# The last tile of a feed-forward stage finished inside the next stage's first step

## The chip, the cores and the metric

The kernel is one program on the 8 cores of one Trainium2 chip. Each core computes its own share of the batch with its own copy of the inputs; no data passes between cores. The metric is the device time in microseconds of the slowest core.

A core has TensorE (PE in the rows: matmuls and transposes through matmul), VectorE (DVE), ScalarE (ACT), GpSimd (POOL), SyncE (SP, which only issues transfers) and 16 DMA engines. The engines run their own instruction streams and meet by semaphores.

## The reference

One layer of an encoder, post-norm, on 17 tiles of 128 rows per core (16 tiles of one prompt sequence, one tile with 4 x 32 rows of sample sequences):

```python
x = post_norm(x, swiglu(modulate(x, sh1, sc1), f1_gate, f1_up, f1_down), 1.0 + gt1, 0.5, ln1_g, ln1_b)
h = modulate(x, sh2, sc2)
rq, rk, rv, rg, aq, ak, av, iq, ik, iw = mixer_inputs(h, pos, w_in)     # h @ w_in, 4168 columns, rotary
# retention heads and attention over selected keys -> mixed
x = post_norm(x, jnp.einsum('btm,md->btd', mixed, w_out), 1.0 + gt2, 1.0, ln2_g, ln2_b)
x = post_norm(x, swiglu(modulate(x, sh3, sc3), f2_gate, f2_up, f2_down), 1.0 + gt3, 0.5, ln3_g, ln3_b)
```

`post_norm(x, out, gate, w, g, b)` is `layer_norm(ALPHA * x + w * gate * out) * g + b`. The change is at the border between the first line and the next two.

## The kernel before

There are four stages, each written in its own function and closed by a fence: the first feed-forward (`ffn_stage(c, 1)`), the projections with retention (`second_stage`), the attention (`third_stage`), and the second feed-forward (`ffn_stage(c, 2)`). Each function writes out five engine programs that walk one hand-written list of steps; the list sets the order on every engine, and the semaphore waits are written by hand.

`fence` (L172 to L183) writes, on every engine, one wait for the last value of each semaphore that the stage used, one after another, in the order in which the semaphores were first named. An engine starts the next stage only when it has walked through all of them. After the first feed-forward there are 70 waits, the same for each engine. `u_xs0`, the store of the last tile's rows, is the 15th of them, so 55 stand behind it. A few semaphores are kept out of the fence because their work belongs to the next stage already: the loads of the first five groups of projection weights (`sw_w0` to `sw_w4`) and of the first two normalised tiles (`b_nb0`, `b_nb1`).

The end of the first feed-forward is the list of steps ("d", 9) to ("d", 16), one for each tile of the second block. In step i:

- TensorE: 44 matmuls of 128 x 512 (L729) into two banks `pY`, after VectorE has emptied the banks of tile i-1 (semaphore `u_ye`).
- VectorE: two products with the gate from `pY` into `T` (L594), residual `ALPHA*x + T` (L598, waits for the transfer `XR` of the residual rows), statistics (L602 to L608), and, after GpSimd's power of -0.5, the shift (L622, in `turn`).
- GpSimd: power (L467), then `affine`: two passes of 128 x 1024 in float32 (L412, L414), whose second writes `XO` (semaphore `u_x`).
- ScalarE: `normalise`, one scaled pass (L520) and one cast into `NB` (L527).
- SyncE: load of the next `XR` (L380, 512 KB), store of `NB` (L388) and of `XO` (L391). At step ("d", 12) it also loads the normalised tiles 0 and 1 back into `NBI` (L785), ahead of its `XR`.

GpSimd issues one 1 MB piece of projection weights (L461) in each of the steps 9 to 13.

The second stage begins, for tile t = 0, with ("x", 0): 8 transposes of `NBI[0]` into the bank `TX` (L939) and two modulating passes on VectorE (L1116, L1118) into `XM`. Then come nine groups ("g", 0, 0) to ("g", 0, 8), each 8 matmuls (L953). Groups 5 to 8 use the weights `WI`, which GpSimd issues as its first work of the stage (L1192, with three loads of cached keys, L1188, between them); they lie where the feed-forward's down weights `WD` lay. Groups 0 and 1 (retention queries and keys) are turned by VectorE (L1130 to L1132) with a table `TAB`, which SyncE loads (L927), and put together by GpSimd (L1202, L1203). ScalarE takes the others out of their banks. Group 7 is followed by six small GpSimd operations (L1236 to L1242).

## Time and profile before

| what | value |
|---|---|
| runs of the kernel | 2153.53, 2159.82, 2159.83 us (median 2159.82) |
| the profiled execution, its own time | 2150.51 us |
| span of the slowest core (3) in it | 2149.2 us; the cores lie between 2125.9 and 2149.2 |
| TensorE busy, slowest core | 85% of the span |
| VectorE, ScalarE, GpSimd busy | 44%, 43%, 39% |
| border between first and second stage, core 3 | about 587 to 642 us |

The span runs from the first to the last instruction of a core; the execution's own time is 1.3 us longer. Times below are microseconds from the start of the span of core 3, unless another core is named. The rows give for each instruction or group its start, its duration and, in brackets, how long the engine had been idle and what ended that.

### The profile page before, as it was taken

Reading aid. Unit: us, or ns where it says so; the run is one execution under the profiler, and the core shown is the slowest. Engines: PE = TensorE matmul, PEld = TensorE weight load, DVE = VectorE, ACT = ScalarE, POOL = GpSimd, SP = SyncE. Lnnn points to the kernel's source line nnn. Section 1 sums busy time; section 2 is a strip of 40 time slices with the busy share of each in tenths; the row PEclk is TensorE's granted clock in tenths of the full one; section 3 lists DMA queues with packets and bytes.
Section 4 is the critical chain, followed back from the end, with each engine's and each line's share of the span. In section 5 each row is a group of like instructions: output and inputs, shape, how many; then the busy total and the mean of one; then the engine's idle time right before and its main releaser. Section 6 shows DMA issues by size and latency. Waiting matters only on the chain.

```text
span 2149.2 us, 41842 instructions; the slowest of 8 cores (2125.9 to 2149.2 us)
## 1 busy us (share of the span) xinstructions
PE 1823.6 (85%) x13091; PEld 899.2 (42%) x13091; DVE 955.8 (44%) x1658; ACT 916.5 (43%) x1579; POOL 843.6 (39%) x1228
## 2 busy tenths in 40 slices
PE   3999999999839989994768877877776999999996
PEld 2545444444315555551225433333333554444442
DVE  1212353112414545443896656787553222541244
ACT  2221342111214544543897788898853112321111
POOL 2001253112436657673454444565652101540025
PEclk9999999999969999996978889899898999999998
DMA  9786546884666998887737711111156565344212
GB/s 156 142 141 97 101 142 133 145 150 109 186 143 167 202 217 191 184 153 172 175 59 149 146 60 46 53 50 48 61 135 169 95 121 98 123 116 73 47 40 98
DMA packets 215073, 262.91 MB, mean 122 GB/s; under 512 B 119871, under 2 KB 148292, under 8 KB 213582
## 3 DMA queue, kind: packets, MB, share of 16 engines
q0 software_dynamic: 54896, 112.75, 32.4%
q1 hardware_dynamic: 159966, 147.48, 23.2%
q8 instruction: 115, 1.88, 0.4%
q14 instruction: 96, 0.79, 0.1%
HBM read 302.65 MB, written 76.56 MB: 176 GB/s over the span
## 4 chain that ended last, share of the span: by engine, by line
PE 56%; DMA 10%; POOL 8%; issue 8%; ACT 7%; DVE 6%; SPq 5%; DVEq 0%; ACTq 0%; POOLq 0%
PE p_pA L677 15%; PE p_pB L683 15%; PE p_pY L729 8%; PE p_Gb L953 7%; DMA s_BIG<-f1gu 2%; DMA ct_scratch<-s_PO 2%; PE p_P L1732 2%; SPq L1662 2%; PE p_Yc L1680 2%; POOL s_XO L414 2%; ACT s_E L1825 2%; DMA s_XR<-xin 2%; POOL s_T L412 2%; DMA s_WI<-w_inP 1%; ACT s_JA L1818 1%
## 5 line engine op out<-in xcount | busy, mean ns | idle before, releaser
L578 DVE TENSOR_TENSOR s_H<-s_S,p_pB 128x512 bf16<-128x512 f32 (+1 forms) x220 | 133.4, 608 | 535.5 <-PE p_pB L683 519.5
L511 ACT ACTIVATE s_S<-p_pA 128x512 f32<-128x512 f32 (+1 forms) x220 | 117.2, 534 | 525.8 <-PE p_pA L677 524.0
L729 PE MATMUL p_pY<-s_WD,s_H 128*128 128x512 bf16 x1496 | 330.0, 382 | 9.9 <-DVE s_T L594 6.1
L729 PEld LDWEIGHTS p_pY<-s_WD,s_H 128*128 128x128 bf16 x1496 | 145.9, 98 | 186.2 <-issue 17.4
L1818 ACT ACTIVATE s_JA<-s_I,s_BS 128x2080 bf16<-128x2080 f32 (+14 forms) x142 | 200.3, 1410 | 48.9 <-POOL s_BS L1999 44.0
L1890 DVE TENSOR_SCALAR_CACHE_REDUCE s_JD<-s_I,s_BS 128x1664 bf16<-128x1664 f32 (+14 forms) x128 | 188.2, 1470 | 64.4 <-POOL s_BS L1999 60.6
L677 PE MATMUL p_pA<-s_BIG 128*128 128x512 bf16 (+1 forms) x880 | 185.8, 355 | 11.4 <-DMA s_BIG<-f1gu 4.9
L677 PE MATMUL p_pA<-s_xmT,s_RB 128*128 128x512 bf16 (+1 forms) x880 | 181.4, 349 | 5.1 <-ACT s_xmT L488 3.1
L683 PE MATMUL p_pB<-s_BIG 128*128 128x512 bf16 (+1 forms) x880 | 182.7, 351 | 0.0
L683 PE MATMUL p_pB<-s_xmT,s_RB 128*128 128x512 bf16 (+1 forms) x880 | 179.9, 347 | 0.0
L1825 ACT ACTIVATE s_E<-p_P 128x512 bf16<-128x512 f32 x306 | 164.8, 598 | 33.4 <-PE p_P L1736 24.8
L953 PE MATMUL p_Gb<-s_BIG,s_XMb 128*128 128x512 bf16 x680 | 162.1, 390 | 2.9 <-DVE s_XMb L1118 2.9
L1732 PE MATMUL p_P<-s_NB,s_M 128*128 128x512 bf16 x272 | 92.9, 427 | 59.8 <-ACT s_E L1825 45.9
L520 ACT ACTIVATE s_T<-s_T,s_mv 128x1024 f32<-128x1024 f32 x34 | 42.2, 1241 | 231.6 <-DVE s_mv L622 231.6
L1999 POOL TENSOR_SCALAR s_BS<-s_BS,s_HK 128x1 f32<-128x1 f32 x270 | 109.7, 406 | 47.0 <-POOL s_BS L1990 23.9
L399 POOL DMA_DIRECT2D s_BIG<-f1gu x44 | 23.5, 534 | 265.1 <-PE p_pB L683 134.6
L399 POOL DMA_DIRECT2D s_RB<-f2gu x40 | 21.5, 538 | 258.7 <-PE p_pB L683 257.4
L1680 PE MATMUL p_Yc<-s_R,s_DIAG 128*128 128x512 bf16 (+4 forms) x360 | 111.0, 400 | 14.1 <-DVE s_I L1964 10.6
L677 PEld LDWEIGHTS p_pA<-s_BIG 128*128 128x128 bf16 x880 | 78.8, 99 | 94.1 <-issue 18.8
L953 PE MATMUL p_Gb<-s_WI,s_XMb 128*128 128x512 bf16 (+1 forms) x544 | 109.0, 350 | 10.5 <-DMA s_WI<-w_inP 7.4
L1862 DVE TENSOR_SCALAR s_R<-p_P 128x512 bf16<-128x512 f32 (+4 forms) x159 | 91.4, 600 | 58.9 <-PE p_P L1699 42.3
L683 PEld LDWEIGHTS p_pB<-s_BIG 128*128 128x128 bf16 x880 | 80.8, 99 | 86.8 <-issue 6.5
(220 smaller groups left out, 2851.7 us busy)
## 6 DMA issues: line engine op xcount, KB each, us to landing
s_BIG<-f1gu POOLq DMA_DIRECT2D x44, 512.0 KB, 7.1
s_RB<-f2gu POOLq DMA_DIRECT2D x44, 512.0 KB, 5.5
s_BIG<-w_condP POOLq DMA_DIRECT2D x34, 512.0 KB, 8.4
ct_scratch<-s_PO SPq DMA_DIRECT2D x40, 256.0 KB, 5.5
s_XR<-xin SPq DMA_DIRECT2D x17, 512.0 KB, 6.5
n_scratch<-s_NB SPq DMA_DIRECT2D x34, 256.0 KB, 2.2
xs_scratch<-s_XO SPq DMA_DIRECT2D x17, 512.0 KB, 3.2
s_TAB<-k_rtab SPq DMA_DIRECT2D x17, 512.0 KB, 7.8
```

The costliest lines, as they stand in the source:

```text
L511: e.activation(out=S[m % 2][:, 0:sn], in_=pA[m % 2][:, 0:sn], func=AF.Silu).then_inc(*hit(s + "_s", m))
L578: e.tensor_tensor(out=H[:, st[2], s0:s0 + sn], in0=S[m % 2][:, 0:sn], in1=pB[m % 2][:, 0:sn], op=ALU.mult).then_inc(*hit(s + "_h", m))
L677: ins = e.matmul(pA[m % 2][:, 0:sn], lhsT=w[:, 0, kc, :], rhs=xmT[:, kc, s0:s0 + sn], start=(kc == 0), stop=(kc == 7))
L683: ins = e.matmul(pB[m % 2][:, 0:sn], lhsT=w[:, 1, kc, :], rhs=xmT[:, kc, s0:s0 + sn], start=(kc == 0), stop=(kc == 7))
L729: ins = e.matmul(pY[half][:, :], lhsT=H[:, f, l0:l0 + 128], rhs=WD[:, f, half * 512:(half + 1) * 512], start=(f == 0), stop=(f == NFC - 1))
L953: ins = e.matmul(G[m % 3][:, 0:n], lhsT=XM[t % 2][:, kc, :], rhs=WI[g][:, kc, :], start=(kc == 0), stop=(kc == 7))
L1680: ins = e.matmul(Y[:, 0:n], lhsT=DIAG[rank[t] % 2][:, 2 * i + par, :], rhs=R[x % 3][:, par, 0:n], start=(i == 0 and par == 0), stop=(i == ...
L1732: e.matmul(P[:, two[par], :], lhsT=mask, rhs=NB4[:].rearrange("p a b -> p (a b)"), start=True, stop=True)
L1818: e.activation(out=JA[:, 0:nk], in_=I[r % NI][:, 0:nk], func=AF.Sign, scale=-1.0, bias=BS[r % NI][:, 3:4], accum_out=BS[r % NI][:, 4:5]).t ...
L1825: e.activation(out=E[g % 4][:, 4 * par:4 * par + 4, :], in_=P[:, banks["Q", g][par], :].rearrange("p (b n) -> p b n", n=128), func=AF.Exp, ...
L1890: e.tensor_scalar(out=JD[:, 0:nk], in0=I[r % NI][:, 0:nk], scalar1=BS[r % NI][:, 3:4], scalar2=None, op0=ALU.is_gt, op1=ALU.add, accum_out ...
L1999: e.tensor_scalar(out=dst, in0=bs[:, 8:9], scalar1=hk[:, sub:sub + 1], scalar2=bs[:, 3:4], op0=ALU.subtract, op1=ALU.add).then_inc(*hit("c ...
```

## The change

The feed-forward's last tile (16) keeps its 44 matmuls in the first stage, but everything behind them moves into the second: the gate products of VectorE (`late_gated`) stand ahead of its first step, the residual and statistics (`late_rest`) ahead of ("g", 0, 2), GpSimd's power (`late_root`) and the affine passes of tile 15 ahead of ("g", 0, 2) and those of tile 16 ahead of ("g", 0, 8), ScalarE's `late_act` ahead of ("g", 0, 6). SyncE's stores of tile 15 follow the loads of the small constants, those of tile 16 follow the stores of step ("g", 0, 8). The 16 semaphores of that work (`LATE`) leave the fence, which then has 54 waits, with `u_y` (TensorE's down products) as the 47th.

The second stage's first input is made ahead of the fence: TensorE transposes `NBI[0]` just before its last 44 matmuls, and VectorE modulates it behind the statistics of tile 15. Its table `TAB[0]` (512 KB) is loaded by SyncE at step ("d", 12), between the two `NBI` loads and `XR`. Buffers change places so that nothing of the late work lies under what the second stage writes first.

```diff
@@ sp of ffn_stage
                             normalised(c, e, j)
+                        e.wait_ge(*at(s + "_tr", 16))
+                        e.dma_start(out=first_table(c), in_=A["rtab"][0]).then_inc(*hit("b_tab0", 0, 16))
...
-                    if t >= 1:
+                    if t >= 1 and (which == 2 or t < 16):
                         store(e, t - 1)
-            store(e, 16)
+            if which == 2:
+                store(e, 16)
@@ pe of ffn_stage
+                    if i == 16 and which == 1:
+                        first = pA[0][:, :].bitcast(BF16).rearrange("p (k n) -> p k n", n=128)
+                        e.wait_ge(*at("b_nb0", 0))
+                        for q in range(8):
+                            ins = e.transpose(first[:, q, :], c.NBI[0][:, q * 128:(q + 1) * 128], c.identb[:])
+                        ins.then_inc(*hit("b_xt", 0))
@@ dve of ffn_stage
+        def first_input(e):
+            first = pA[0][:, :].bitcast(BF16).rearrange("p (k n) -> p k n", n=128)
+            e.wait_ge(*at("b_xt", 0))
...
+            e.tensor_tensor(out=XF[:], in0=first, in1=columns(c.XG[:], 0), op=ALU.mult).then_inc(*hit("b_xf", 0))
+            e.wait_ge(*own("b_xf"))
+            e.tensor_tensor(out=first_columns(c), in0=XF[:], in1=columns(c.XH[:], 0), op=ALU.add).then_inc(*hit("b_xm", 0))
@@ sp of second_stage
-            load(e, 0)
             load(e, 1)
...
+            c.late_sp(e, 15)
...
+                    if t == 0:
+                        c.late_sp(e, 16)
@@ pe of second_stage
+                    if (t, g) == (0, 2):
+                        e.wait_ge(*at("u_ye", (16, 0)))
@@ act of second_stage
+            e.wait_ge(*at("u_ye", (16, 1)))
             for st in order:
                 k = st[0]
+                if st == ("g", 0, 6):
+                    c.late_act(e)
@@ dve of second_stage
+            c.late_gated(e)
             for st in order:
                 k = st[0]
+                if st == ("g", 0, 2):
+                    c.late_rest(e)
@@ pool of second_stage
+                if st == ("g", 0, 2):
+                    c.late_root(e)
+                    c.late_affine(e, 15)
+                    e.wait_ge(*at("u_ye", (16, 1)))
+                if st == ("g", 0, 8):
+                    c.late_affine(e, 16)
```

GpSimd from the end of the feed-forward into the second stage, before. `s_XO` is the result of the affine passes, `s_WI` the weights of groups 5 to 8, `s_PK` cached keys.

```order
L467 TENSOR_TENSOR s_mv<-s_mv,s_half 128x1
L412 TENSOR_TENSOR s_T<-s_T,s_LNG 128x1024
L414 TENSOR_TENSOR s_XO<-s_T,s_LNB 128x1024
L1192 DMA s_WI<-w_inP 128x4096 x2
L1188 DMA s_PK<-ck 128x2x512
L1192 DMA s_WI<-w_inS 128x1088
L1188 DMA s_PK<-ck 128x2x512
L1192 DMA s_WI<-w_inP 128x4096
L1188 DMA s_PK<-ck 128x2x512
L1202 TENSOR_TENSOR s_QKb<-s_Q_0 128x4x64
```

The same place after, up to the first operation behind group 7 (L423 is the power, L432 and L434 the affine passes, L1275 and L1271 the loads, L1291 and L1292 what GpSimd does for groups 0 and 1).

```order
L423 TENSOR_TENSOR s_mv<-s_mv,s_half 128x1
L1275 DMA s_WI<-w_inP 128x4096 x2
L1271 DMA s_PK<-ck 128x2x512
L1275 DMA s_WI<-w_inS 128x1088
L1271 DMA s_PK<-ck 128x2x512
L1275 DMA s_WI<-w_inP 128x4096
L1271 DMA s_PK<-ck 128x2x512
L1291 TENSOR_TENSOR s_QKb<-s_Q_0 128x4x64
L1292 TENSOR_TENSOR s_QKb<-s_Q_0 128x4x64
L1291 TENSOR_TENSOR s_QKb<-s_Q_1 128x4x64
L1292 TENSOR_TENSOR s_QKb<-s_Q_1 128x4x64
L423 TENSOR_TENSOR s_mv<-s_mv,s_half 128x1
```

Two pairs of affine passes and one power have gone from ahead of the weight loads to behind the work of groups 0 and 1; the weight loads now follow the power of tile 15 directly.

SyncE around step ("d", 12), before: the store of tile 10's rows, the two `NBI` loads, `XR` of tile 12, the stores of tile 11.

```order
L391 DMA xs_scratch<-s_XO 128x1024
L785 DMA s_NBI<-n_scratch 128x1024 x2
L380 DMA s_XR<-xin 128x1024
L388 DMA n_scratch<-s_NB 128x1024
L391 DMA xs_scratch<-s_XO 128x1024
```

After, with `s_XB` as the place that holds the table:

```order
L407 DMA xs_scratch<-s_XO 128x1024
L849 DMA s_NBI<-n_scratch 128x1024 x2
L387 DMA s_XB<-k_rtab 128x1024
L395 DMA s_XR<-xin 128x1024
L404 DMA n_scratch<-s_NB 128x1024
L407 DMA xs_scratch<-s_XO 128x1024
```

One load of 512 KB stands between the `NBI` loads and `XR` of tile 12.

TensorE at the border, before: 352 matmuls of eight tiles, the transposes, and then groups 0 to 4.

```order
L729 MATMUL p_pY<-s_WD,s_H 128x512 x352
L939 MATMUL p_TX<-s_identb,s_NBI 128x128 x8
L953 MATMUL p_Gb<-s_BIG,s_XMb 128x512 x40
L961 MATMUL p_TQ<-s_identb,s_QKb 128x128 x8
L953 MATMUL p_Gb<-s_WI,s_XMb 128x512 x8
```

After:

```order
L778 MATMUL p_pY<-s_WD,s_H 128x512 x308
L760 MATMUL p_pA<-s_identb,s_NBI 128x128 x8
L778 MATMUL p_pY<-s_WD,s_H 128x512 x44
L1027 MATMUL p_Gb<-s_BIG,s_XB 128x512 x40
L1035 MATMUL p_TQ<-s_identb,s_QKb 128x128 x8
```

The 8 transposes moved ahead of the last tile's 44 matmuls, and groups 0 to 4 follow those directly.

## Rows read from the trace of the kernel before

**Rows 1.** Spans and mean granted TensorE clock, cores 3 and 6.

```profile
core 3: 2149.2 us, clock 0.929
core 6: 2148.2 us, clock 0.927
```

**Rows 2.** Timeline of core 3, last down product to the second stage's first instructions.

```profile
577.50 9.66 PE L729 MATMUL p_pY<-s_WD,s_H 128*128 128x512 bf16 x44 [0.39 <-DVE s_T L594]
587.27 0.69 DVE L594 TENSOR_TENSOR s_T<-p_pY,s_GB 128x512 f32<-128x512 f32 x1 [1.46 <-PE p_pY L729]
...
608.90 1.15 POOL L1192 DMA_DIRECT2D s_WI<-w_inP  x2 [6.90 <-issue]
...
611.10 1.01 PE L939 MATMUL p_TX<-s_identb,s_NBI 128*128 128x128 bf16 x8 [23.93 <-issue]
```

**Rows 3.** Chain that ended last, core 3: start, duration, what.

```profile
602.07 2.84 DMA xs_scratch<-s_XO
...
612.09 30.06 DMA s_WI<-w_inP
```

**Rows 4.** Timeline of core 3, groups of step 0 on TensorE, then the next step.

```profile
615.02 11.51 PE L953 MATMUL p_Gb<-s_BIG,s_XMb 128*128 128x512 bf16 x40 [2.91 <-DVE s_XMb L1118]
...
630.47 1.89 PE L953 MATMUL p_Gb<-s_WI,s_XMb 128*128 128x512 bf16 x8 [1.32 <-DMA s_WI<-w_inP]
...
635.68 0.63 PE L953 MATMUL p_Gb<-s_WI,s_XMb 128*128 128x136 bf16 x8 [3.10 <-DMA s_WI<-w_inS]
...
642.39 3.57 PE L953 MATMUL p_Gb<-s_WI,s_XMb 128*128 128x512 bf16 x8 [6.08 <-DMA s_WI<-w_inP]
...
651.01 0.73 POOL L1202 TENSOR_TENSOR s_QKb<-s_Q 128x256 bf16<-128x256 f32 x1 [10.42 <-PE p_UPb L996]
```

**Rows 5.** Busy time of PE, PEld, DVE, ACT, POOL; granted clock, DMA share, GB/s.

```profile
608.90:642.20 33.30, 17.89 (x92) 8.48 (x92) 8.29 (x11) 4.20 (x8) 10.78 (x17) 0.76 0.98 190
648.00:960.00 312.00, 288.18 (x2169) 164.68 (x2167) 159.28 (x350) 153.36 (x247) 208.29 (x280) 0.98 0.87 192
534.00:548.00 14.00, 11.62 (x48) 4.82 (x46) 4.39 (x9) 2.29 (x2) 5.11 (x5) 0.88 0.95 256
```

**Rows 6.** Timeline of core 3, SyncE's issues and what waits for XR, tiles 12 to 14.

```profile
534.44 0.32 SPq L391 DMA_DIRECT2D xs_scratch<-s_XO  x1
534.85 1.32 SPq L785 DMA_DIRECT2D s_NBI<-n_scratch  x2
...
547.95 2.20 DVE L598 SCALAR_TENSOR_TENSOR s_T<-s_XR,s_T 128x1024 f32<-128x1024 f32 x1 [5.25 <-DMA s_XR<-xin]
549.14 0.32 SPq L391 DMA_DIRECT2D xs_scratch<-s_XO  x1
...
560.50 1.42 DVE L598 SCALAR_TENSOR_TENSOR s_T<-s_XR,s_T 128x1024 f32<-128x1024 f32 x1 [6.04 <-DMA s_XR<-xin]
560.91 0.32 SPq L391 DMA_DIRECT2D xs_scratch<-s_XO  x1
...
571.90 1.77 DVE L598 SCALAR_TENSOR_TENSOR s_T<-s_XR,s_T 128x1024 f32<-128x1024 f32 x1 [5.68 <-DMA s_XR<-xin]
```

**Rows 7.** Timeline of core 3, one VectorE pass alone and beside GpSimd's passes.

```profile
578.13 1.23 DVE L598 SCALAR_TENSOR_TENSOR s_T<-s_XR,s_T 128x1024 f32<-128x1024 f32 x1 [0.17 <-DVE s_T L594]
...
581.99 2.35 POOL L414 TENSOR_TENSOR s_XO<-s_T,s_LNB 128x1024 f32<-128x1024 f32 x1
...
587.94 2.34 POOL L412 TENSOR_TENSOR s_T<-s_T,s_LNG 128x1024 f32<-128x1024 f32 x1 [3.10 <-ACT s_NB L527]
588.93 2.43 DVE L598 SCALAR_TENSOR_TENSOR s_T<-s_XR,s_T 128x1024 f32<-128x1024 f32 x1 [0.97 <-DMA s_XR<-xin]
```

**Rows 8.** Timeline of core 6, last down product and first weight load.

```profile
579.89 11.08 PE L729 MATMUL p_pY<-s_WD,s_H 128*128 128x512 bf16 x44 [3.71 <-DVE s_T L594]
611.26 1.15 POOL L1192 DMA_DIRECT2D s_WI<-w_inP  x2 [6.88 <-issue]
```

**Rows 9.** Who waited for whom, core 3, 648 to 965 us (total, times, longest).

```profile
ACT s_PO L1098 <- DMA ct_scratch<-s_PO: 20.2, 4, 6.4
```

More of the change, by code:

```diff
@@ L305, in ffn_stage @@
         NB = [sb("NB%d" % i, [128, D], BF16) for i in range(2 if which == 1 else 0)]
-        XB = [sb("XB%d" % i, [128, D], BF16) for i in range(3)]
-        XF = sb("XF", [128, 8, 128])
+        XB = [c.XB[:, i, :] for i in range(3)] if which == 1 else [sb("XB%d" % i, [128, D], BF16)[:] for i in range(3)]
+        XF = c.XF if which == 1 else sb("XF", [128, 8, 128])
         c5 = sb("c5", [128, 8, 5])
@@ L403, in xload, with root @@
             e.dma_start(out=dst, in_=rows_of(x_bf, tile[t])).then_inc(*hit(name, t, 16))
+        def root(e, i):
+            e.wait_ge(*at(s + "_var", i))
+            e.tensor_tensor(out=mv[i % 2][:, 2:3], in0=mv[i % 2][:, 2:3], in1=c.half[:], op=ALU.pow).then_inc(*hit(s + "_root", i))
         def affine(e, i):
@@ L465, in pool @@
                         e.wait_ge(*own(s + "_eps"))
-                    e.wait_ge(*at(s + "_var", i))
-                    e.tensor_tensor(out=mv[i % 2][:, 2:3], in0=mv[i % 2][:, 2:3], in1=c.half[:], op=ALU.pow).then_inc(*hit(s + "_root", i))
-                    affine(e, i)
+                    if which == 2 or i < 16:
+                        root(e, i)
+                    if which == 2 or i < 15:
+                        affine(e, i)
         def act(e):
@@ L513, in act @@
                     normalise(e, st[1] - 9)
-                elif st[0] == "d" and st[1] >= 8:
+                elif st[0] == "d" and st[1] >= 8 and (which == 2 or st[1] < 16):
                     normalise(e, st[1])
@@ L589, in dve @@
                         e.wait_ge(*at("c_x", 15 + i))
+                    if which == 1 and i == 16:
+                        continue
                     if i >= 2:
                         e.wait_ge(*at(s + "_x", i - 2))
-                    for half in range(2):
-                        e.wait_ge(*at(s + "_y", (i, half)))
-                        e.tensor_tensor(out=T_[:, half * 512:(half + 1) * 512], in0=pY[half][:, :],
-                                        in1=GB[:, kind, half * 512:(half + 1) * 512], op=ALU.mult).then_inc(*hit(s + "_ye", (i, half)))
@@ L596, in dve @@
-                    e.wait_ge(*own(s + "_ye"))
-                    e.wait_ge(*at(s + "_xr%d" % (i % 2), i))
-                    e.scalar_tensor_tensor(out=T_[:], in0=XR[i % 2][:], scalar=ALPHA, in1=T_[:], op0=ALU.mult,
-                                           op1=ALU.add).then_inc(*hit(s + "_res", i))
-                    e.wait_ge(*own(s + "_res"))
-                    for half in range(2):
-                        e.bn_stats(out=st2[:, half, :], in_=T_[:, half * 512:(half + 1) * 512]).then_inc(*hit(s + "_n1"))
@@ new lines, in dve, with gated @@
+                    if which == 1 and i == 15:
+                        first_input(e)
+                    turn(e, i)
+        def gated(e, i):
+            T_ = T[i % 2]
+            kind = 0 if tile[i] < 16 else 1
+            for half in range(2):
+                if which == 2 or i < 16:
+                    e.wait_ge(*at(s + "_y", (i, half)))
+                e.tensor_tensor(out=T_[:, half * 512:(half + 1) * 512], in0=pY[half][:, :],
+                                in1=GB[:, kind, half * 512:(half + 1) * 512], op=ALU.mult).then_inc(*hit(s + "_ye", (i, half)))
@@ new lines, in rest @@
+        def rest(e, i):
+            T_, st2, mv_ = T[i % 2], st_[i % 2], mv[i % 2]
+            e.wait_ge(*own(s + "_ye"))
+            e.wait_ge(*at(s + "_xr%d" % (i % 2), i))
+            e.scalar_tensor_tensor(out=T_[:], in0=XR[i % 2][:], scalar=ALPHA, in1=T_[:], op0=ALU.mult,
+                                   op1=ALU.add).then_inc(*hit(s + "_res", i))
+            e.wait_ge(*own(s + "_res"))
+            for half in range(2):
+                e.bn_stats(out=st2[:, half, :], in_=T_[:, half * 512:(half + 1) * 512]).then_inc(*hit(s + "_n1"))
+            e.wait_ge(*own(s + "_n1"))
+            if i >= 2:
+                e.wait_ge(*at(s + "_n", i - 2))
+            e.bn_aggr(out=mv_[:, 0:2], in_=st2[:].rearrange("p a b -> p (a b)")).then_inc(*hit(s + "_n1"))
+            e.wait_ge(*own(s + "_n1"))
+            e.tensor_scalar_add(out=mv_[:, 2:3], in0=mv_[:, 1:2], scalar1=LN_EPS).then_inc(*hit(s + "_var", i))
@@ L731, in pe, with late_gated, late_rest @@
                         ins.then_inc(*hit(s + "_y", (i, half)))
+        def late_gated(e):
+            e.wait_ge(*at(s + "_x", 14))
+            gated(e, 16)
+        def late_rest(e):
+            rest(e, 16)
+            turn(e, 16)
         sp(nc.sync)
@@ L737, in ffn_stage @@
         pool(nc.gpsimd)
-        fence(c, keep=["sw_w%d" % g for g in range(5)] + ["b_nb0", "b_nb1"] if which == 1 else ())
+        if which == 1:
+            c.late_sp = store
+            c.late_act = lambda e: normalise(e, 16)
+            c.late_gated = late_gated
+            c.late_rest = late_rest
+            c.late_root = lambda e: root(e, 16)
+            c.late_affine = affine
+        fence(c, keep=["sw_w%d" % g for g in range(5)] + ["b_nb0", "b_nb1", "b_tab0", "b_xt", "b_xf", "b_xm"] + LATE if which == 1 else ())
 def second_order():
@@ L1247, in pool @@
                     e.dma_start(out=c.CVS[b][q * 512:(q + 1) * 512, :], in_=A["cv"][b][q * 512:(q + 1) * 512, :]).then_inc(*hit("sw_cv", (b, q), 16))
+            for j in range(2):
+                e.wait_ge(*at("u_ns%d" % j, 16 - j))
             for r in range(2):
```

63 lines of the change are left out of this document (38 added, 25 removed).

## The prediction

> **What bounds the kernel now.** I began with the spans of the cores [rows 1]: core 3 ends last, core 6 is 1.0 us behind it, so both must get faster. The timeline at the border shows the place. TensorE's last down product ends at 577.50 + 9.66 = 587.16, and its next instruction, the transposes of the second stage, starts at 611.10 after 23.93 us idle [rows 2]. The reader is to see there that nothing in between belongs to TensorE: what runs is the tail of tile 16. The chain of waits names its end: the store of that tile, issued at 602.07, lands 2.84 later, at 604.91 [rows 3], and only then do the 55 waits of the fence behind it let GpSimd issue the first `WI` load at 608.90 and TensorE begin at 611.10 [rows 2].
>
> But TensorE's start isn't what ends step 0. The chain goes through a load of `WI`, from 612.09 to 642.15 [rows 3], and TensorE waits for weights before group 6 (1.32 us), group 7 (3.10) and group 8 (6.08, starting at 642.39) [rows 4]. In this stretch the DMA engines are busy 98% of the time at 190 GB/s [rows 5]. So step 0 ends when the weight loads end, and they end some 33.3 us after GpSimd issues the first: 642.15 - 608.90 = 33.25. What the change is worth is how much earlier that issue stands, less what is added to the transfers ahead of it and beside it.
>
> Ahead of it, the down products are themselves paced by transfers. VectorE waits 5.25, 6.04 and 5.68 us for the residual rows `XR` of tiles 12, 13 and 14 [rows 6]. Tile 14 is handed on through tile 15 to the last product, which waits for VectorE [rows 2]. A transfer put ahead of `XR` of tile 12 is therefore on the path.
>
> **The change, part by part, on core 3.**
>
> 1. *The last tile's tail leaves the border.* From the last product's end to GpSimd's first `WI` issue it takes 608.90 - 587.16 = 21.74 us now. After, it takes a semaphore and the rest of the fence: VectorE started 0.11 us behind the product (587.27) [rows 2], then 7 waits are left behind `u_y`. GpSimd's walk through 55 waits and the start of its queue took 608.90 - 604.91 = 3.99. By count alone 7 waits are 0.5; I add 0.6 that doesn't shrink with the count (an estimate), so 0.1 + 0.5 + 0.6 = 1.2. Bounds 0.6 and 4.1. Taken out: 21.74 - 1.2 = 20.5.
>
> 2. *The table ahead of `XR` of tile 12.* 512 KB more on SyncE's queue. The trace has a twin: the two `NBI` loads, also 512 KB, stand ahead of the same `XR`, and ahead of no other. From the store of the rows to VectorE's use of `XR` it takes 547.95 - 534.44 = 13.51 with them, and 560.50 - 549.14 = 11.36 and 571.90 - 560.91 = 10.99 without [rows 6]. So 512 KB cost 2.15 to 2.5; I take 2.3. The lower bound is nothing (the engines are at 95% there [rows 5], but a gap may take some of it), the upper is the 512 KB at half of the 256 GB/s of that stretch, 4.1. Each step behind it hangs on the one before, so nothing gives it back. By the Trainium skill, DMA: Bandwidth & Descriptors, section Queues, rings and completion order, each DMA engine takes turns between the queues that have work for it; SyncE's queue would then get half of the engines as long as the weight load beside it lasts, and the term would be the upper bound rather than the twin's price. The sum goes by the twin.
>
> 3. *The transposes ahead of the last product.* 8 of them took 1.01 at half clock [rows 2]. TensorE idles 0.39 before that product anyway, so I take 0.3; bounds 0 and 1.0. On core 6 the idle time there is 3.71 [rows 8], and they are free.
>
> 4. *Modulation of the first tile on VectorE.* Two passes over 128 x 1024, at 1.23 each when alone [rows 7], behind tile 15's statistics. TensorE's last product waits for none of it. GpSimd's affine passes of tile 14 lie beside it and end at 584.34. A VectorE pass that met such a pass took 2.43 instead of 1.23: it started at 588.93, with GpSimd's running until 590.28 [rows 7]. By the Trainium skill, SBUF — State Buffer, section SBUF: two separate sides, the two engines hold a shared pair of ports in turn and the loser waits for the whole instruction; 590.28 + 1.23 = 591.51 against the measured 591.36, so the trace agrees. Priced by the rows, the new passes may delay GpSimd by 1.23 to 2.4 in all; it has from 584.3 to 589.8 before `u_y` comes, so zero. Without that cover it would be up to 2.4.
>
> 5. *TensorE.* It has the fence to walk itself after its last product. Before, its 55 waits took 611.10 - 604.91 = 6.2; 54 now, so about 6.1. With the product's end at 587.16 + 2.3 + 0.3 = 589.8 it starts group 0 at 595.9. Groups 0 to 4 take 11.5 with a cold start (the clock is 0.76 over the stretch, a mix of the two levels) [rows 4, 5], the next two reach their wait for group 6's weights 630.47 - 1.32 - 615.02 = 14.1 behind group 0, at 610.0. The weights of group 6 would be there at 630.47 - 608.90 = 21.6 behind the issue at 591.0, 612.6. So TensorE is ready first, by 2.6, and neither its clock nor the wait for VectorE's gate products (2 x 0.69, done by about 592) costs anything.
>
> 6. *The late work inside step 0.* GpSimd's `affine` of tile 15 (2 x 2.35 [rows 7]) and a small power must fit between groups 1 and 7. Group 7's weights come 26.8 behind the first issue, at 617.8; GpSimd begins the late work when VectorE has turned group 1 and done the residual: 595.9, two fifths of 11.5, and some 7 for the passes of the two engines in turn, so about 608 by estimate, and ends at 613. `affine` of tile 16 follows group 7's six small operations (some 4, an estimate), from about 622 to 627; its next work is 651.01 - 642.39 = 8.6 behind the start of group 8 [rows 4], so at 634. Zero both times, with 4.8 and 7 of cover. SyncE waits for `XO` of tile 15 until 613 with the loads of tile 2 queued behind it; they are needed in step 1, after 630. Zero.
>
> 7. *Transfers beside the weights.* The table of tile 0 (0.5 MB) leaves the stretch, the two stores of tile 15 (0.25 and 0.5 MB) enter it: 0.25 MB more at 190 GB/s, 1.3. Bounds 0 and 3.9 (0.75 MB, all ahead). The two stores of tile 16 (0.75 MB) fall into step 1, in a stretch with DMA at 87% and TensorE at 288 of 312 [rows 5]; bounds 0 and 3.9, I take 0.5, near nothing, since TensorE is the nearer bound there.
>
> Sum on core 3: 20.5 - 2.3 - 0.3 - 1.3 - 0.5 = 16.1. Core 6 has 611.26 - 590.97 = 20.3 where core 3 has 21.74, and no term 3: 20.3 - 1.2 - 2.3 - 1.3 - 0.5 = 15.0. Core 3 would end at 2133.1, core 6 at 2133.2: a gain of 16.0 on the slowest. The profiled execution would go from 2150.5 to 2134.5. It is 9.3 under the median of the runs shown, 2159.8, which becomes 2143.8. I predict 2144.
>
> **The rivals.**
>
> *The transfers take more of it.* The upper bounds of terms 2 and 7 together: 20.5 - 4.1 - 0.3 - 3.9 - 3.9 = 8.3, or about 2151. For it: the engines are nearly full in all three stretches. Against: the twin, and that the third stretch is TensorE's.
>
> *Nearly all of it stays.* Terms 2, 3 and 7 at nothing: 20.5, or 2139. For it: the transfers are at 95%, not 100%; the weight loads may take turns in a way that lets them end first.
>
> *The stages behind absorb it.* The slowest core is then set by something behind step 0 whose time doesn't move. For it: cores differ by 23 us in span. Against: no engine waits for another core, and each core's later stages hang on its own second stage by the fence. The gain would be under 6.5.
>
> *Slower, by the stores in the second stage.* ScalarE waits there 4 times, 20.2 us in all, for the store that frees `PO` [rows 9], and TensorE waits behind it for its bank. If the 0.75 MB more, and a stage without its slack at the start, made these stores late in every step, the waits would have to grow by the whole 16 before the change costs anything and by 22.5 for slower by over 0.3%, from 20.2 to 43: 2166. Against: the stores of tile 16 are there in one step of 17.
>
> *It doesn't do what it says.* If one more semaphore of the late work were left in the fence, the border would stay near 24 us and only the table's 2.3 would be new: 2162. The 16 names cover all that the late work signals, so I give it next to nothing.
>
> **How the numbers follow.** The forecast (gain of 12 to 20) gets 0.62, the transfers 0.17, nearly all 0.08, the absorbed gain 0.08, slower 0.04, the last 0.01. A measurement of this kernel can tell about 0.3%, 6.5 us. Faster by more: the first three, 0.87; within it: absorbed and the last, 0.09; slower 0.04. The range takes in the first three cases: at the top the transfer rival and 2 us, 2153; at the bottom the fastest run shown, 2153.5, less 20.5, so 2133.
>
> **What the profile after would show.** Right: about 6 us instead of 24 idle on TensorE between the last down product and group 0; the first `WI` load issued 1.2 us behind the product; 13.5 + 2.3 from the store to `XR` of tile 12; the last weights landing 33 to 36 us behind the first issue; the affine passes of tiles 15 and 16 between groups. Wrong: group 0 waiting for anything but the fence, group 2 waiting for `u_ye`, GpSimd still in `affine` when group 7 or step 1 needs it, the last down product later than 590 on core 3, or longer waits for `PO` in step 1 and later.

## The result, and the profile after

The changed kernel takes 2142.48 us (median of 11 runs), the kernel before 2159.82 (median of 11). The ratio is 0.9929, 95% interval 0.9912 to 0.9946: 15.3 us faster, with 11.7 to 19.0 as the interval. In some executions of any version the cores of one die show a lower granted clock and take longer; the ratio leaves these out (hence 15.3 and not the 17.3 between the medians), and as the profile of e8, in the table below, is one of them, its stretches are those of cores 4 to 7. The prediction was 16.0 (2144). The profiled execution took 2137.83; its slowest core is again core 3, now 12.7 us shorter than in [rows 1]. The columns are those of the rows ahead.

```profile
core 3: 2136.5 us, clock 0.929
...
core 6: 2116.1 us, clock 0.935
```

First the border, timeline of core 3, which answers to [rows 2] and [rows 4]. Line numbers are those of the changed kernel: L778 is the down product, L1275 the `WI` loads, L1027 the projection groups.

```profile
588.75 11.00 PE L778 MATMUL p_pY<-s_WD,s_H 128*128 128x512 bf16 x44 [2.76 <-DVE s_T L625]
...
600.83 1.15 POOL L1275 DMA_DIRECT2D s_WI<-w_inP  x2 [3.77 <-issue]
...
601.77 8.79 PE L1027 MATMUL p_Gb<-s_BIG,s_XB 128*128 128x512 bf16 x40 [2.02 <-issue]
...
613.97 1.89 PE L1027 MATMUL p_Gb<-s_WI,s_XB 128*128 128x512 bf16 x8 [2.96 <-DMA s_WI<-w_inP]
...
622.10 3.57 PE L1027 MATMUL p_Gb<-s_WI,s_XB 128*128 128x512 bf16 x8 [5.80 <-DMA s_WI<-w_inP]
...
626.92 0.63 PE L1027 MATMUL p_Gb<-s_WI,s_XB 128*128 128x136 bf16 x8 [0.99 <-DMA s_WI<-w_inS]
...
636.12 3.44 PE L1027 MATMUL p_Gb<-s_WI,s_XB 128*128 128x512 bf16 x8 [8.56 <-DMA s_WI<-w_inP]
```

The product ends at 599.75 and the first weight load is issued 1.08 behind it, where it was 21.74. TensorE idles 2.02 instead of 23.93, and then waits for weights: 2.96 before group 5, which did not wait before, 5.80 before group 6, 0.99 before group 7 and 8.56 before group 8. Group 8 starts 35.29 behind the first issue (33.49 before). Groups 0 to 4 take 8.79, not 11.51. The chain of core 3 again ends in the last load of `WI`, with the tail gone ahead of it:

```profile
589.76 10.00 PE p_pY L778 x42
...
599.78 0.02 POOLq L182
599.80 0.04 issue
...
600.15 0.02 POOLq L182
600.17 0.04 issue
600.21 0.02 POOLq L182
600.23 0.60 issue
600.83 1.15 POOL s_WI L1275 x2
...
604.01 31.77 DMA s_WI<-w_inP
```

Eight waits of the fence, 0.06 apart, then 0.60 to the issue, then the last weight load. Next SyncE's queue at tile 12, which answers to [rows 6]; L387 is the early table:

```profile
539.53 0.32 SPq L407 DMA_DIRECT2D xs_scratch<-s_XO  x1
539.94 1.17 SPq L849 DMA_DIRECT2D s_NBI<-n_scratch  x2
541.20 1.20 SPq L387 DMA_DIRECT2D s_XB<-k_rtab  x1
542.49 0.41 SPq L395 DMA_DIRECT2D s_XR<-xin  x1
...
557.34 1.23 DVE L632 SCALAR_TENSOR_TENSOR s_T<-s_XR,s_T 128x1024 f32<-128x1024 f32 x1 [7.77 <-DMA s_XR<-xin]
```

From the store to the use of `XR` it is 17.81 on this core, 13.51 before. One core in one execution is not enough to size such a term, so the stretches are given as means of the eight cores. All of them stand in one table, for the two kernels, each profiled twice, and for the experiments of the next section. Each ratio is to the kernel before on the same chip, but not all versions ran on one chip.

| kernel | store to XR, tile 12 | step 9 to first WI issue | WI issue to group 0 | WI issue to group 8 | step 9 to group 8 | ratio (95%) |
|---|---|---|---|---|---|---|
| before | 14.8 | 108.9 | 6.11 | 32.9 | 141.8 | 1 |
| e11: before again | 15.2 | 109.6 | 6.12 | 32.8 | 142.3 | 1 |
| changed | 17.3 | 91.3 | 0.94 | 35.0 | 126.3 | 0.9929 (0.9912 to 0.9946) |
| e0: changed again | 17.7 | 92.7 | 0.93 | 35.8 | 128.5 | 0.9927 (0.9900 to 0.9954) |
| e1: late tail only | 15.1 | 89.4 | 4.61 | 33.2 | 122.6 | 0.9919 (0.9882 to 0.9957) |
| e9: early tile only | 17.3 | 112.5 | 2.29 | 31.4 | 143.8 | 1.0001 (0.9987 to 1.0015) |
| e2: table behind XR 16 | 15.0 | 89.6 | 0.92 | 33.3 | 122.9 | 0.9915 (0.9888 to 0.9943) |
| e3: stores of 15 later | 17.3 | 92.0 | 0.92 | 31.8 | 123.7 | 0.9927 (0.9907 to 0.9947) |
| e4: XR a step earlier | 5.6 | 87.1 | 0.92 | 33.2 | 120.3 | 0.9904 (0.9873 to 0.9935) |
| e5: keys behind weights | 17.0 | 91.8 | 0.93 | 28.3 | 120.1 | 0.9904 (0.9887 to 0.9921) |
| e8: e2, e4, e5 together | 5.6 | 82.5 | 0.46 | 25.4 | 107.9 | 0.9878 (0.9863 to 0.9893) |
| e10: e8 and e3 | 5.6 | 81.0 | 0.81 | 27.4 | 108.4 | 0.9867 (0.9841 to 0.9893) |
| e13: e10 again | 5.6 | 82.5 | 0.81 | 28.2 | 110.7 | 0.9848 (0.9817 to 0.9878) |
| e12: e10, no early tile | 5.7 | 84.2 | 4.52 | 27.9 | 112.1 | 0.9839 (0.9809 to 0.9869) |

Times are us. "Step 9" is the start of the first down product of the second block; group 8 is the last of step 0 to wait for weights, so the sixth column, which is the third and the fifth together, holds all that the change touches. Against 142.1 for the kernel before it falls by 15.8 in the changed kernel and 13.6 in the repeat; the ratios say 15.3 and 15.8. So the gain arises there. Whether the stages behind give a little of it back is open: from group 8 to the end it is, in the mean of the cores, 1499.9 in the changed kernel against 1497.5 and 1501.1 in the two profiles of the kernel before, and 1507.7 in e0, whose chip is also slower for the kernel before, by about 10 us.

Two more pieces. The first tile's passes beside GpSimd's on core 3 (timeline; L650 and L652 the new passes, L432 and L434 `affine` of tile 14, L423 the power of tile 15), to be held against [rows 7]:

```profile
592.79 1.23 DVE L650 TENSOR_TENSOR s_XF<-p_pA,s_XGi 128x1024 f32<-128x1024 bf16 x1 [0.16 <-issue]
593.22 2.34 POOL L434 TENSOR_TENSOR s_XO<-s_T,s_LNB 128x1024 f32<-128x1024 f32 x1
594.12 2.53 DVE L652 TENSOR_TENSOR s_XB<-s_XF,s_XHi 128x1024 bf16<-128x1024 f32 x1
595.52 1.54 POOL L423 TENSOR_TENSOR s_mv<-s_mv,s_half 128x1 f32<-128x1 f32 x1
```

And the late work inside step 0 on GpSimd (`affine` of tile 15, then of tile 16, and its next work), with the stage behind (as [rows 5]) and the waits for `PO` (as [rows 9]):

```profile
610.69 2.33 POOL L432 TENSOR_TENSOR s_T<-s_T,s_LNG 128x1024 f32<-128x1024 f32 x1
...
613.16 2.34 POOL L434 TENSOR_TENSOR s_XO<-s_T,s_LNB 128x1024 f32<-128x1024 f32 x1
...
634.27 2.34 POOL L434 TENSOR_TENSOR s_XO<-s_T,s_LNB 128x1024 f32<-128x1024 f32 x1
...
643.60 0.73 POOL L1291 TENSOR_TENSOR s_QKb<-s_Q 128x256 bf16<-128x256 f32 x1 [6.99 <-PE p_UPb L1072]
```

```profile
648.00:960.00 312.00, 288.56 (x2215) 165.35 (x2213) 156.05 (x338) 157.75 (x257) 215.04 (x286) 0.99 0.87 191
```

```profile
ACT s_PO L1177 <- DMA ct_scratch<-s_PO: 17.6, 4, 5.7
```

### The profile page after: what moved, and what is told of

It reads as the page before. It is cut to its first block, busy times and chain, and to the rows that moved or that the text cites. A ratio compares the mean times of both kernels' runs of the same rounds, so it can differ in the third digit from the quotient of the medians.

```text
span 2136.5 us, 41853 instructions; the slowest of 8 cores (2116.1 to 2136.5 us)
## 1 busy us (share of the span) xinstructions
PE 1828.0 (86%) x13091; PEld 897.8 (42%) x13091; DVE 954.8 (45%) x1658; ACT 917.1 (43%) x1579; POOL 843.3 (39%) x1228
## 4 chain that ended last, share of the span: by engine, by line
PE 57%; DMA 9%; issue 9%; POOL 8%; ACT 7%; DVE 6%; SPq 3%; DVEq 0%; ACTq 0%; POOLq 0%
PE p_pA L720 15%; PE p_pB L726 15%; PE p_pY L778 9%; PE p_Gb L1027 7%; DMA s_XR<-xin 2%; DMA s_BIG<-f1gu 2%; ACT s_JA L1909 2%; DMA ct_scratch<-s_PO 2%; PE p_Yc L1771 2%; PE p_P L1823 2%; DMA s_WI<-w_inP 1%; ACT s_E L1916 1%; DVE s_JD L1981 1%; POOL s_XO L434 1%; SPq L1753 1%
## 5 line engine op out<-in xcount | busy, mean ns | idle before, releaser
L778 PE MATMUL p_pY<-s_WD,s_H 128*128 128x512 bf16 x1496 | 332.2, 383 | 15.3 <-DVE s_T L625 11.5
L778 PEld LDWEIGHTS p_pY<-s_WD,s_H 128*128 128x128 bf16 x1496 | 146.4, 99 | 193.0 <-issue 25.3
L720 PEld LDWEIGHTS p_pA<-s_xmT,s_RB 128*128 128x128 bf16 x880 | 79.7, 98 | 88.8 <-issue 7.6
L1902 ACT ACTIVATE s_R<-p_P 128x512 bf16<-128x512 f32 (+4 forms) x201 | 98.8, 539 | 39.2 <-PE p_P L1790 23.1
```

The costliest lines, as they stand in the source:

```text
L720: ins = e.matmul(pA[m % 2][:, 0:sn], lhsT=w[:, 0, kc, :], rhs=xmT[:, kc, s0:s0 + sn], start=(kc == 0), stop=(kc == 7))
L778: ins = e.matmul(pY[half][:, :], lhsT=H[:, f, l0:l0 + 128], rhs=WD[:, f, half * 512:(half + 1) * 512], start=(f == 0), stop=(f == NFC - 1))
```

## The experiments

The theory is the sum of the prediction: the gain is the tail out of the way of the first weight load; the early tile adds a table to the down products and gives nothing in the measured time. The rivals tried against it: the early tile is a part of the gain; the transfers put elsewhere cost nothing, or far more.

**e0 and e11, the two kernels again.**

> The changed kernel itself, on the chip of the next three, so that they can be set against it as well as against the kernel before. Theory (border 20.4 us gained, 2.4 given back by the table ahead of XR of tile 12, 2 by slower weight loads): ratio 0.993. Rival (the stages behind got slower too, by some 2.6 us as the two profiles have it on the mean of the cores): the same ratio, but the stretch from the third stage's first transfer to the end again 2 to 3 us longer than in the kernel before; by the theory that difference is chance and goes to within 1 us or turns round.

> The kernel before, profiled once more: how far the stretches of one and the same program lie apart from execution to execution. If by 3 us or less for the mean of the eight cores up to the third stage, the differences between the versions' stretches can be read; if by 5 or more, only the timed ratios tell.

The ratio is as expected. The other question of e0 stays open, as said above, since its chip is another one than e11's. The stretches of one program lie 0.5 apart (before) and 2.2 apart (changed) in the sixth column. Differences of 3 us in the table can be read; smaller ones can't.

**e1 and e9, one half each.** e1 has only the late tail: the table's load, the transposes and the modulation of the first tile go back to the second stage.

```diff
-                        e.wait_ge(*at(s + "_tr", 16))
-                        e.dma_start(out=first_table(c), in_=A["rtab"][0]).then_inc(*hit("b_tab0", 0, 16))
...
-                    if which == 1 and i == 15:
-                        first_input(e)
...
-                    if i == 16 and which == 1:
-                        first = pA[0][:, :].bitcast(BF16).rearrange("p (k n) -> p k n", n=128)
...
         def sp(e):
+            load(e, 0)
             load(e, 1)
...
```

> Only the tail is late; table, transposes and modulation of the first tile stand in the second stage again. Theory (step 0 ends with its weight loads, so an early first input is worth nothing, and the table ahead of XR costs 2.4 us): 1 to 2.5 us faster than the changed kernel; down products as long as in the kernel before (87.9 us from step 9 to the last product, mean of the cores), group 0 some 5 us later after the border than in the changed kernel, group 8 no later behind the first weight issue than 35 us. Rival (TensorE's start decides): 2 to 4 us slower than the changed kernel.

e9 has only the early tile; the tail is written ahead of the fence again, and the fence waits for it.

```diff
...
+            store(nc.sync, 15)
+            store(nc.sync, 16)
+            normalise(nc.scalar, 16)
+            late_gated(nc.vector)
+            late_rest(nc.vector)
+            affine(nc.gpsimd, 15)
+            root(nc.gpsimd, 16)
+            affine(nc.gpsimd, 16)
-        fence(c, keep=["sw_w%d" % g for g in range(5)] + ["b_nb0", "b_nb1", "b_tab0", "b_xt", "b_xf", "b_xm"] + LATE if which == 1 else ())
+        fence(c, keep=["sw_w%d" % g for g in range(5)] + ["b_nb0", "b_nb1", "b_tab0", "b_xt", "b_xf", "b_xm"] if which == 1 else ())
...
```

> The other half alone: the first tile of the projections is loaded, transposed and modulated ahead of the last down product and its table comes early, as in the changed kernel, but the whole tail of tiles 15 and 16 (store, normalise, root, affine, gated product) stands ahead of the fence again. Theory A (the border's 21 us are the tail, and group 0's start is not what the stage waits for): last product to first weight load's issue is 21 to 22 us again, group 0 starts 0.9 us behind that issue and not 6.1, the start of group 8 stays 33 to 35 us behind it, and the time is that of before plus the 2.4 us by which the table's load stretches the down products: ratio 1.000 to 1.002. Theory B (the early first tile is what gives the gain): ratio near 0.997, 6 us below before.

Timeline of core 3 of e1, first weight load and groups 0 and 8:

```profile
588.67 1.15 POOL L1263 DMA_DIRECT2D s_WI<-w_inP  x2 [3.41 <-issue]
...
593.54 11.74 PE L1016 MATMUL p_Gb<-s_BIG,s_XB 128*128 128x512 bf16 x40 [3.42 <-DVE s_XB L1189]
...
621.65 3.57 PE L1016 MATMUL p_Gb<-s_WI,s_XB 128*128 128x512 bf16 x8 [9.30 <-DMA s_WI<-w_inP]
```

The same of core 3 of e9, from the last down product on:

```profile
581.48 11.34 PE L777 MATMUL p_pY<-s_WD,s_H 128*128 128x512 bf16 x44 [2.74 <-DVE s_T L624]
...
613.64 1.15 POOL L1274 DMA_DIRECT2D s_WI<-w_inP  x2 [6.68 <-issue]
...
615.94 10.38 PE L1027 MATMUL p_Gb<-s_BIG,s_XB 128*128 128x512 bf16 x40 [23.12 <-issue]
```

In e1 group 0 starts 3.7 us later than in the changed kernel (4.61 against 0.94, means), and group 8 still waits 9.30 for its weights and isn't later: 33.2 behind the issue. The whole gain is there, 0.9919, though the interval of this ratio (0.9882 to 0.9957) would by itself also allow the 2 to 4 us of the rival; it is the stretches and e9 that speak against it. The table's 2.2 to 2.6 at tile 12 are given back (15.1 against 17.3 and 17.7). In e9 the border is 613.64 - 592.82 = 20.82 again and TensorE idles 23.12 with its input ready; the ratio is 1.0001, whose interval shuts out the 0.997 of the rival. The half that was meant to start TensorE earlier is, with the price of its table, worth nothing in the measured time, and the half that starts GpSimd's queue earlier is worth all.

**e2, the table's place.** The load stands behind that of `XR` of tile 16.

```diff
-                        e.wait_ge(*at(s + "_tr", 16))
-                        e.dma_start(out=first_table(c), in_=A["rtab"][0]).then_inc(*hit("b_tab0", 0, 16))
...
                     e.dma_start(out=XR[t % 2][:], in_=rows_of(x_res, tile[t])).then_inc(*hit(s + "_xr%d" % (t % 2), t, 16))
+                    if t == 16 and which == 1:
+                        e.wait_ge(*at(s + "_tr", 16))
+                        e.dma_start(out=first_table(c), in_=A["rtab"][0]).then_inc(*hit("b_tab0", 0, 16))
```

> The changed kernel with the table's load behind XR of tile 16 instead of ahead of XR of tile 12. Theory: the down products get back what the table cost, 90.3 to about 88 us on the mean of the cores, and XR of tile 12 comes 14.8 instead of 17.3 us behind the store; 2.4 us faster than the changed kernel. Rival (the longer down products are chance, or the load costs the same wherever it stands): no faster, XR of tile 12 still at 17.

Tile 12's interval is 15.0 as without the table, and step 9 to the first issue is 89.6 against 91.3 and 92.7. The ratio, 0.9915, would fit the 2.4 us, but its interval can't tell it from the changed kernel's. Over all kernels with the table ahead of tile 12, and otherwise the old order of the loads, the interval is 17.0 to 17.7; over those without, 14.8 to 15.2.

**e3, the stores of tile 15 just ahead of those of tile 16.**

```diff
-            c.late_sp(e, 15)
             for st in order:
...
+                        c.late_sp(e, 15)
                         c.late_sp(e, 16)
```

> The changed kernel with the two stores of tile 15 (and the one of its n) moved behind the waits for tile 16's results, so that they leave about 10 us later, just ahead of tile 16's. It asks whether these stores are what makes the stretch from the first weight load's issue to group 8's start 34.96 us (35.82 in the repeat) against 32.93 before. Theory A (the term of the prediction, stores beside the weights cost their bytes): that stretch falls by 1 to 2 us, and the time by as much, to a ratio about 0.0007 below the changed kernel's 0.9927. Theory B (what lengthens it is what was already queued when the loads were issued, or chance of the execution): stretch unchanged within 1 us. Both leave the total ratio between 0.990 and 0.994.

The stretch falls from 35.0 and 35.8 to 31.8, more than either theory had. The ratio stays at 0.9927; 3.6 us less would be 0.9910, which lies inside its interval, so whether the whole kernel gains by it is open. Nor is the fall in the stretch the price of the stores alone, because the edit moves two things. On SyncE's queue the loads of tile 2 (`NBI` 0.25 MB, table 0.5 MB) stand behind the wait for tile 15's rows. On core 3 they are issued 15.2 and 15.9 behind the first weight load in the changed kernel, and 3.1 and 7.8 in e3 (3.3 and 14.0 in the kernel before).

**e5, the keys behind the weights.**

```diff
             for g in range(5, 9):
...
-                if g > 5:
-                    pload(e, g - 6)
+            for u in range(3):
+                pload(e, u)
```

> The changed kernel with GpSimd's three 256 KB loads of cached keys issued behind all four weight loads and not between them. Theory A (step 0 of the second stage waits for bytes: about 3.3 MB of weights, 0.75 MB of keys and 0.5 MB of table land at 190 to 200 GB/s): group 6 comes about 1.3 us and group 8 about 3 to 4 us earlier (stretch to group 8's start near 31.5 instead of 34.96), and the total falls by 3 us, ratio near 0.991, unless the keys are then late. Theory B (the loads share the engines equally whatever the order of issue): stretch within 1 us of 34.96, and the same total.

Core 3 of e5, timeline of GpSimd's first loads and TensorE's group 8:

```profile
594.20 1.15 POOL L1275 DMA_DIRECT2D s_WI<-w_inP  x2 [4.91 <-issue]
...
596.39 2.16 POOL L1271 DMA_DIRECT2D s_PK<-ck  x3
...
619.80 3.57 PE L1027 MATMUL p_Gb<-s_WI,s_XB 128*128 128x512 bf16 x8 [5.79 <-DMA s_WI<-w_inP]
```

Group 8 starts 25.6 behind the first issue on this core and 28.3 in the mean, 6.7 to 7.5 sooner than in the changed kernel, and the ratio is 0.9904 against 0.9927 and 0.9929, about 5 us lower, though the intervals overlap. So the order of issue on the queue matters, and step 0 is bound by its weights. The size is more than the expectation's sum of bytes, which also counted one load too many: only two of the three key loads (0.5 MB) stood ahead of the last weight load, 2.8 us at the 188 GB/s of the changed kernel's stretch. The traces of core 3 show where the rest can come from. From the first weight load to group 8, GpSimd's queue moved 4.20 MB and SyncE's 2.39 in the changed kernel, 3.54 and 1.45 in e5: 1.6 MB less, which is 8.5 of the 9.7 us on this core. The larger part is SyncE's transfers, which in e5 fall behind group 8; that they are a cause and not only a result of the shorter stretch wasn't tested.

**e4, each `XR` load one step earlier on SyncE's queue** (in both feed-forwards, which share the function).

```diff
-                    if t >= 2:
-                        e.wait_ge(*at(s + "_res", t - 2))
-                    e.dma_start(out=XR[t % 2][:], in_=rows_of(x_res, tile[t])).then_inc(*hit(s + "_xr%d" % (t % 2), t, 16))
+                    for r in (0, 1) if t == 0 else (t + 1,):
+                        if r > 16:
+                            continue
+                        if r >= 2:
+                            e.wait_ge(*at(s + "_res", r - 2))
+                        e.dma_start(out=XR[r % 2][:], in_=rows_of(x_res, tile[r])).then_inc(*hit(s + "_xr%d" % (r % 2), r, 16))
```

> The changed kernel with each XR issued one step earlier on SyncE (ahead of the store that waits for the affine passes). Theory (the down products of tiles 9 to 16 are paced by XR queued behind that store and beside the 1 MB weight loads, not by TensorE): VectorE's waits for XR vanish, the stretch from step 9 to the last product falls from 90 to about 77 us (8 tiles of 9.5), and the kernel is 10 to 13 us faster than the changed one, ratio to before about 0.987. Rival (the DMA engines are full there, so the same transfers end at the same time in any order): under 4 us.

Tile 12 no longer waits, but tile 13 does on every core, and tile 14 on most. Core 6 of e4, timeline of tile 13's load, issued in step 12, and of its use:

```profile
536.95 1.67 SPq L852 DMA_DIRECT2D s_NBI<-n_scratch  x2
...
538.71 0.40 SPq L387 DMA_DIRECT2D s_XB<-k_rtab  x1
539.20 0.38 SPq L398 DMA_DIRECT2D s_XR<-xin  x1
...
546.30 0.62 POOL L484 DMA_DIRECT2D s_BIG<-w_inP  x1
...
555.39 0.62 POOL L484 DMA_DIRECT2D s_BIG<-w_inP  x1
...
567.02 1.23 DVE L635 SCALAR_TENSOR_TENSOR s_T<-s_XR,s_T 128x1024 f32<-128x1024 f32 x1 [15.58 <-DMA s_XR<-xin]
```

That load is under way for 27.7 us, behind the two `NBI` loads and the table and beside 1 MB weight loads. With the steps shorter the same bytes (two `NBI` loads, the table, five weight loads) meet in less time, and the down products come to 86.0, not to the 77 expected. (These are the third column less the 1.1 behind the last product.) The ratio, 0.9904, is about 5 us below the changed kernel's, where 10 to 13 were expected. A third to two thirds of the miss was the table: without it the same order gives 79.9 to 81.4 (e10, e8, e13) and 83.1 (e12).

**e8, e10, e13 and e12, the parts together.** e8 is e2, e4 and e5; e10 adds e3; e13 is e10 again; e12 is e10 with the early tile taken out as in e1.

> A combination: each residual-input load one step earlier on SyncE's queue, the rotation table behind the load of tile 16, the keys behind the weights. Theory A (bytes beside the down products bound them): the stretch from step 9 to the last product is about 2.4 us shorter than with the earlier loads alone (86.0 to 83.6), the stretch to group 8's start 31.5, together some 6 us below the changed kernel: ratio near 0.989. Theory B (the weight loads in the same stretch set the end, so the table's place no longer matters): down products near 86, total ratio 0.990 to 0.991, as with the earlier loads alone.

> The combination (loads of the residual input one step earlier, the table behind the load of tile 16, keys behind the weights) and the stores of tile 15 just ahead of those of tile 16. Theory A (each of them takes bytes off the same two stretches): step 9 to the last product 81 to 84 us, group 8 starts 24 to 26 us behind the first weight load's issue, ratio 0.986 to 0.988, at or a little below the combination without the stores (0.9878). Theory B (what comes earlier in step 0 is absorbed later, as with the stores alone): the same stretches, ratio 0.988 to 0.990.

> The full combination once more, on the same chip as the one without the early tile. Its ratio should come out at 0.985 to 0.989 again, and below the changed kernel's 0.9927; the stretch from step 9 to the last product at 79 to 82 us and group 8 at 25 to 28.

> The combination without the early first tile: tail late, each residual-input load one step earlier, keys behind the weights, stores of tile 15 ahead of tile 16's; the first tile's load, table, transposes and modulation stand in the second stage as in the kernel before. Theory A (the early tile alone gave nothing on the clock, since step 0 waits for weights): step 9 to the last product near 80, group 0 starts 4.6 us behind the first weight load's issue and not 0.9, group 8 within 1.5 us of the full combination's 27.4, ratio within 0.0015 of 0.9867. Theory B (with the weights some 7 us earlier than in the changed kernel the early tile has become worth its 3.7 us): group 8 at 29 to 31, ratio 0.988 to 0.989.

Core 3 of e10, timeline: `XR` of tile 13, the first weight load, groups 0 and 8.

```profile
533.98 1.05 SPq L396 DMA_DIRECT2D s_XR<-xin  x1
...
548.98 3.40 DVE L636 SCALAR_TENSOR_TENSOR s_T<-s_XR,s_T 128x1024 f32<-128x1024 f32 x1 [1.71 <-DMA s_XR<-xin]
...
582.05 1.15 POOL L1279 DMA_DIRECT2D s_WI<-w_inP  x2 [3.94 <-issue]
...
582.96 10.48 PE L1031 MATMUL p_Gb<-s_BIG,s_XB 128*128 128x512 bf16 x40 [2.00 <-issue]
...
610.42 3.57 PE L1031 MATMUL p_Gb<-s_WI,s_XB 128*128 128x512 bf16 x8 [3.32 <-DMA s_WI<-w_inP]
```

The combination is 1.3 to 1.5% faster than the kernel before, about 29 to 33 us, and beats the changed kernel in both timings (0.9867 and 0.9848; their intervals end at 0.9893 and 0.9878, below 0.9912). The sixth column of e10 and e13 stands 34 and 31 below the kernel before. Not every expectation was met: group 8 came 25.4 behind the first issue in e8 and not 31.5, and 27.4 and 28.2 in e10 and e13, so e3's move brought nothing that shows on top of e5's order; and in e12 the last product ended 83.1 behind step 9 and not near 80. Without the early tile (0.9839, beside 0.9848 on the same chip) no difference shows again, and group 8 is at 27.9 against 28.2: even with the weights 7 us sooner, group 0's 3.7 us are covered by them. That version is the simpler of the two.

## Why the prediction was right, and which steps missed

The sign, the size and the mechanism held: predicted 16.0, measured 15.3 (11.7 to 19.0). By its own steps:

1. *The tail leaves the border: held.* Predicted 1.2 from product to first issue; 1.08 on core 3, and 1.07 to 1.09 on every core whose last product is whole in the trace.

2. *The table: held.* Predicted 2.3 by the twin; tile 12's interval grew by 2.1 to 2.9 (14.8 and 15.2 to 17.3 and 17.7), and e1 and e2 give it back. From step 9 to the last product it is 2.7 in the mean (87.9 and 88.6 to 90.3 and 91.6). The upper bound of 4.1, the two queues in equal turns, isn't what these runs show: core 3 alone showed 4.3, but the means of eight cores in the five executions with the table there were 2.0 to 2.7 above the 15.0 without. That each DMA engine takes turns between the queues is stated by the Trainium skill, DMA: Bandwidth & Descriptors, section Queues, rings and completion order; this case's means stay well under the half for each queue that the prediction drew from it.

3. *The transposes: nothing,* predicted 0.3. They took 0.61 and the product waited for VectorE anyway, 2.76.

4. *Modulation beside GpSimd: held.* The second pass took 2.53 instead of 1.23. GpSimd's pass ended at 593.22 + 2.34 = 595.56, and 595.56 + 1.23 = 596.79 against a measured end of 596.65; the power of tile 15 behind it took 1.54 and ended at 597.06, ahead of the product's end at 599.75. The shared pair of ports of the Trainium skill, SBUF — State Buffer, section SBUF: two separate sides, agrees with this trace a second time.

5. *TensorE's start: missed, at no cost.* The step said that its walk through the fence begins behind the product and takes 6.1; group 0 started 2.02 behind it. The waits of the fence on TensorE (`PEldq`, its sequencer) show why, first in the changed kernel, then in the kernel before, core 3, with the times of the first and the last:

```profile
L182 PEldq EVENT_SEMAPHORE  x54: 51/51/51, 595.7 to 601.5; - x54
```

```profile
L182 PEldq EVENT_SEMAPHORE  x70: 51/51/51, 583.1 to 610.9; - x70
```

The walk does take 5.7, near the 6.1, but it begins 4.0 ahead of the end of the last product (599.75), while its matmuls still run. In the kernel before it also began 4.1 ahead of the product's end and then stood at the tail's semaphores. Groups 0 to 4 then took 8.79 on core 3, not 11.5: again in e0 and e13, with 10.4 to 11.7 on core 3 of the other versions. Group 6's weights came 21.3 behind the first issue (predicted 21.6), but TensorE had waited 5.80 for them and 2.96 for group 5's, not 2.6 in all. It changed nothing in the time, as the step also said: TensorE was ready ahead of the weights, and e1 made group 0 3.7 later for nothing.

6. *The late work: held.* `affine` of tile 15 ended at 615.50, which is 14.7 behind the first weight load's issue and not 22 as predicted (613 with the issue at 591.0), and GpSimd then idled 12.6 before its work for group 7; that of tile 16 ended at 636.61, 7.0 ahead of GpSimd's next work.

7. *Transfers beside the weights: missed in size.* Predicted 1.3; group 8 came 2.1 and 2.9 later behind the first issue. The step priced the net bytes, 0.25 MB. That the table gave back its 0.5 MB isn't borne out: e1 has it in the stretch (33.2) and e2 hasn't (33.3). In the changed kernel group 7 came even sooner than before, 24.4 behind the issue against 25.7 in the mean of the cores; the loss falls between it and group 8. There the rows of tile 15 are stored (615.59 on core 3), and the loads of tile 2, which stood behind that store on SyncE's queue, follow at 616.00 and 616.71. Step 6 of the prediction had put this wait of SyncE at nothing. e3 moves both away from that place and gains 3.2 to 4.0 in the stretch, near the upper bound of 3.9; it doesn't part the stores from the loads. In e1 and e2 the same stores stand there and the stretch is 33.2 and 33.3, so part of the 2.1 to 2.9 is unexplained and can be scatter between executions. For the stores in step 1 no loss can be seen: TensorE is busy 288.56 of 312 (288.18 before), and the waits for `PO` fell to 17.6.

The steps' sum by the runs: the border was 21.0 in the mean of the cores whose last product is whole, less 1.08, less 2.5 for the table, less 2.5 beside the weights, which leaves 14.9. That this is so near 15.3, and both so near 16.0, is in part luck: term 7 was 1.2 too small, and of the terms for the transposes and for the stores in step 1, 0.8 together, nothing sure was seen. The forecast core by core did not hold: 2133.1 and 2133.2 for cores 3 and 6, measured 2136.5 and 2116.1. One sign was badly chosen: "the last down product later than 590 on core 3". It ended at 599.75 and the prediction was right; step 9 had started 5.1 later there, in code that the change doesn't touch, and the stretch from there was 92.9 in this execution against 89.6 and 85.4 in the two of the kernel before.

The rivals. The interval of the gain, 11.7 to 19.0, shuts out the absorbed gain (under 6.5), the 8.3 of the transfers rival and the 20.5 of nearly all. Against absorption speaks also that 142.1 less the sixth column lies within the interval of the ratio for every version but e8, whose stretches are of four cores only. Slower by the stores is out, by the time and by the waits for `PO`. The transfers rival was partly at work in term 7, and not in term 2.

## What to carry to other kernels

Where a stage starts behind a fence and then waits for its weights, what counts is when its first weight load is issued; an input made ready ahead of the fence buys idle time, as e9 (no gain) and e1 (all of it) show. Price an added transfer by a twin on the same queue, as a mean over the cores, and don't set a transfer that enters a full stretch off against one that leaves: look also at what waits behind it on its queue, and when that will start. Then look at the order of the loads on the queue that the stage waits for: moving three small loads behind the weights brought the last weights some 7 us forward, and about 5 us in the time by ratios whose intervals overlap.
